# Output projection of a two-layer trunk: third token tile's products moved into the last chunk of the recurrence

### Which function is being tuned?

```
tok, q_mem = rwkv7_mix(x, ...)
mem_out = memory_cross_attention(q_mem, k_mem, v_mem)
mixed = jnp.concatenate([tok, mem_out], axis=-1) @ w_out[1]
x = layer_norm(DEEPNORM_ALPHA * x + mixed, ln1_g[1], ln1_b[1])
scores = jax.nn.sigmoid(x @ w_router)          # first step of the MoE
```

### Which lines change?

The first piece of the projection is done inside the last chunk's z, between its two groups of products, and the pieces after it move up by one place; one more place is used, before the gate of chunk 2. The four places that this and the end of the phase give are taken by tile 2's products (`project_third`, four products each): two calls between the last bonus and the last gate, two behind that gate. `output_projection` then makes only tile 3's products (its argument goes from 2 to 3), turns tile 0 behind them instead of ahead of them, and TensorE's wait for three additions is dropped.

```diff
--- before.py
+++ after.py
@@ -1549,9 +1549,7 @@
                             for k in w_out.ORDER:
                                 last = w_out.product(pe, t, n, k)
                             last.then_inc(made, 1)
-                        if t == 2:
-                            tiles.turn(pe, ln, 0)
-                    pe.wait_ge(added, 3)
+                    tiles.turn(pe, ln, 0)
                 else:
                     pe.wait_ge(w_out.loaded, 16)
                     for t in range(NT):
@@ -1670,7 +1668,7 @@
         w_out = LateOutWeights(K, weights_scope, L, R.bT_kT, R.Tm_W0)
         rwkv_chunks(K, R, j, g2, bases, attend, w_out)
     shared = SharedExpert(K, L)
-    output_projection(K, L, w_out, shared, 2)
+    output_projection(K, L, w_out, shared, 3)
     weights_scope.close()
     return shared
 
@@ -2273,13 +2271,15 @@
                         last = pe.matmul(B[g][:, (h % GH) * P:(h % GH + 1) * P], Xm[:, h, :], W[n % 2][:, h, :], start=True, stop=True)
                     last.then_inc(w6_made, 1)
 
-                def z(c):
+                def z(c, between=None):
                     if c:
                         pe.wait_ge(y_kept, 2 * c)
                         pe.wait_ge(s_done, c)
                     pe.wait_ge(a_kept, NH * (c + 1))
                     for h in range(NH):
                         last = pe.matmul(slot(h), A[:, h, KA_], R.V[:, c, h * HD:(h + 1) * HD], start=(h < 2), stop=(c == 0), skip_group_check=True)
+                    if between is not None:
+                        between()
                     for h in range(NH) if c else ():
                         i, p = heads(h)
                         last = pe.matmul(slot(h), ARv[p, i, c, 0:P], S[c % 2][p, i, :], start=False, stop=True, skip_group_check=True)
@@ -2379,6 +2379,12 @@
                     for i in range(4):
                         w_out.product(pe, i // 2, i % 2, k)
 
+                def project_third(q):
+                    if q == 0:
+                        pe.wait_ge(y_kept, 2 * NT)
+                    for k in w_out.ORDER[4 * (q % 2):4 * (q % 2) + 4]:
+                        w_out.product(pe, 2, q // 2, k)
+
                 pe.wait_ge(loaded, 32)
                 pe.transpose(B[EVEN][:, 0:TILES], offset_rows[:], K.ident[0:TILES, 0:TILES]).then_inc(offset_t, 1)
                 x5(0)
@@ -2389,7 +2395,7 @@
                 pe.wait_ge(offset_made, 1)
                 for c in range(NT):
                     n = c + 1
-                    z(c)
+                    z(c, (lambda: project(0)) if n == NT else None)
                     if n < NT:
                         l_products(pe, n)
                     if c:
@@ -2398,7 +2404,7 @@
                     if c:
                         variances(c - 1)
                     if n == NT:
-                        project(0)
+                        project(1)
                     if n < NT:
                         state(c)
                     y(c)
@@ -2407,10 +2413,12 @@
                     if c:
                         spread_rstd(c - 1)
                         if n == NT:
-                            project(1)
+                            project(2)
                         bonus(c - 1)
                     if n < NT:
                         tw5(n)
+                    if n == NT:
+                        project(3)
                     if c:
                         gate(c - 1)
                     if n < NT:
@@ -2421,17 +2429,19 @@
                                 w6(n, q // 2)
                         if n < NT - 1:
                             turn_tokens(pe, n)
-                project(2)
+                project(4)
                 deviations(NT - 1)
-                project(3)
+                project(5)
                 variances(NT - 1)
-                project(4)
+                project(6)
                 spread_rstd(NT - 1)
-                project(5)
+                project(7)
                 bonus(NT - 1)
-                project(6)
+                project_third(0)
+                project_third(1)
                 gate(NT - 1)
-                project(7)
+                project_third(2)
+                project_third(3)
 
             @block.scalar
             def _(act):
```

### Where does the old version spend its time?

The page is one execution under the profiler, slowest core; times in us unless marked ns, Lnnn a source line. Parts: engine busy times, 40 slices in busy tenths (PEclk is TensorE's granted clock), DMA queues, the critical chain, the costliest instruction groups (busy, mean ns, idle before and its releaser), DMA issues. The chain is left out here.

```text
span 2205.0 us, 32976 instructions
## 1 busy us (share of the span) xinstructions
PE 1921.4 (87%) x11132; PEld 1119.4 (51%) x11133; DVE 799.8 (36%) x2154; ACT 366.9 (17%) x824; POOL 289.0 (13%) x375
## 2 busy tenths in 40 slices
PE   9999999798979797788988679999799888877777
PEld 4575545365545454444443358865356454544443
DVE  3101743532323232225544654524533232222226
ACT  2001631011101010011344322110011010100010
POOL 6000000011111111100016221200011111111110
PEclk9999999899999999999999679998899999999999
DMA  6210121799999999973221110022669999999976
GB/s 230 76 58 22 55 72 61 287 373 421 419 421 388 421 406 422 421 294 126 67 61 54 24 26 1 1 77 100 265 266 400 416 420 392 421 421 421 422 304 271
DMA packets 143416, 540.50 MB, mean 245 GB/s; under 512 B 30814, under 2 KB 68246, under 8 KB 93550
## 3 DMA queue, kind: packets, MB, share of 16 engines
q1 hardware_dynamic: 122030, 489.14, 55.3%
q0 software_dynamic: 21312, 50.37, 6.0%
HBM read 521.06 MB, written 45.61 MB: 257 GB/s over the span
## 5 line engine op out<-in xcount | busy, mean ns | idle before, releaser
L632 PE MATMUL bank<-W,XT 128*64 128x256 f32 x4608 | 529.1, 385 | 104.5 <-DMA W<-in_w_exp_up_dram 50.3
L632 PEld LDWEIGHTS bank<-W,XT 128*64 128x64 f32 x4608 | 352.2, 139 | 302.9 <-DMA W<-in_w_exp_gate_dram 74.8
L667 PE MATMUL bank<-W,ht 128*64 128x512 f32 x1152 | 279.1, 628 | 40.9 <-DMA W<-in_w_exp_down_dram 36.2
L667 PEld LDWEIGHTS bank<-W,ht 128*64 128x64 f32 x1152 | 87.1, 143 | 175.4 <-issue 135.6
L1839 PE MATMUL bank<-XT,rin_w 128*128 128x512 f32 x352 | 160.2, 611 | 0.0
L1142 PE MATMUL bank<-XT,foxw 128*128 128x512 f32 x320 | 137.8, 592 | 0.0
L643 DVE TENSOR_TENSOR gu<-sig,bank 128x256 f32<-128x256 f32 x72 | 30.3, 421 | 280.9 <-ACT sig L639 280.9
L645 DVE TENSOR_TENSOR h<-gu,bank 128x256 f32<-128x256 f32 x72 | 30.4, 422 | 248.6 <-PE bank L632 248.5
L1839 PEld LDWEIGHTS bank<-XT,rin_w 128*128 128x128 f32 x352 | 67.8, 196 | 87.4 <-issue 87.1
L618 ACT ACTIVATE XT<-bank 128x512 f32<-128x512 f32 x74 | 44.2, 597 | 382.1 <-PE bank L610 382.1
L1142 PEld LDWEIGHTS bank<-XT,foxw 128*128 128x128 f32 x320 | 60.6, 190 | 76.4 <-issue 76.4
(11 more groups left out here) (407 smaller groups left out, 2481.5 us busy)
## 6 DMA issues: line engine op xcount, KB each, us to landing
W<-in_w_exp_gate_dram SPq DMA_DIRECT2D x128, 1024.0 KB, 18.6
W<-in_w_exp_up_dram SPq DMA_DIRECT2D x128, 1024.0 KB, 20.6
W<-in_w_exp_down_dram SPq DMA_DIRECT2D x128, 1024.0 KB, 19.1
W<-y_rows SPq DMA_DIRECT2D x8, 2048.0 KB, 14.1
foxw<-in_fox_w_in_dram SPq DMA_DIRECT2D x13, 1024.0 KB, 5.5
rin_w<-in_rwkv_w_in_dram SPq DMA_DIRECT2D x22, 512.0 KB, 4.0
W<-y_rows SPq DMA_DIRECT2D x8, 1024.0 KB, 21.0
w_out<-in_w_out_dram SPq DMA_DIRECT2D x1, 4096.0 KB, 13.1
```

The source lines that it names most:

```text
L632: last = pe.matmul((gate, up)[m][64 * a:64 * a + 64, :], xt[s][:, k, 64 * a:64 * a + 64], K.W[:, w, a, m, k * FE:(k + 1) * FE], start=(k = ...
L667: last = pe.matmul(B[5 + half][64 * a:64 * a + 64, :], ht[:, j, 64 * a:64 * a + 64], K.W[:, w, a, 2, at:at + 512], start=(j == 0), stop=(j ...
```

### How long did it take before?

| | |
|---|---|
| median of 3 runs | 2211.26 us |
| lowest and highest | 2207.89 and 2214.14 us |
| the profiled execution's own time | 2206.76 us |
| its span | 2205.0 us |
| TensorE busy | 1921.4 us (87%) |
| VectorE busy | 799.8 us (36%) |
| ScalarE busy | 366.9 us (17%) |
| granted clock, mean of the span | 0.953 |

### What was expected?

TensorE was taken to bind the chunk phase, busy for 26.47 of 26.50 us. A last root 4.1 us later plus about 1.4 us of lower clock made it 5.5 us slower: 2216.5 us, range 2211 to 2222 us.

### What happened to the run time?

New time over old: 1.0043, so close to no change.

The changed kernel takes 2220.6 us (median of 8 runs, 2217.0 to 2224.4) against 2211.56 us before (8 runs), a ratio of 1.0043 with a 95% interval of 1.0032 to 1.0055: 9 us slower. The profiled execution has a span of 2217.4 us against 2205.0 us.

What follows compares the result with a forecast made beforehand.

Steps and rivals of the forecast that it cites:

- The chunk phase is full: Chunk phase: tile 2's products, about 13.7 us, are not hidden; less 1.1 us of wait, the next phase starts 12.6 us later.
- only VectorE's 8.5 us of waits go: Output projection's phase: VectorE starts 12.6 us later but loses 8.5 us of waits, so tile 3's root comes 4.1 us later.
- TensorE idles until tile 0 is copied: Output projection's phase: TensorE, through with tile 3 near 1524.5 us, idles until tile 0's copy near 1529 us.
- The strongest way to the other side: Logits and turns run at full clock right behind the products, giving back about 5 us, to end near 2210 us.
- What follows shifts unchanged: After the output projection's phase: everything was taken to move by the same delay, with no further gain or loss.
- the clock term: Logits of tiles 0 and 1: earlier, longer idling brings the lower clock there, costing 1 to 3 us, about 1.4.

### Why was the prediction right, and which term was too small?

The main cause of the 9 us: the third tile's products, moved into a phase in which TensorE had next to no idle time, put off the start of all four layer norms by 12.6 us. VectorE's waits for products shrink by 8.2 us in return, so the last norm, and with it the end, comes 4.4 us later at the same clock. The other 4.6 us of the 9 are put down to TensorE's clock: ScalarE's copies stand behind the square roots of these norms, TensorE waits 3.64 us for the first copy, and the low clock then extends over all the logits. With tile 2's products alone moved the kernel took 2221.2 us, the whole loss; with the pieces alone moved 2211.8 us, none. With TensorE's waits filled by unused products the changed kernel took 2211.8 us, 8.8 us less.

In what follows a root is the square root of one tile's layer norm, and the last root is that of tile 3. Parts are counted from the last chunk's z to the start of the output projection's phase, from there to the last root, and from the root to the end of the phase.

- *The chunk phase is full, so the phase behind it starts 12.6 us later (13.7 us of products less a wait of 1.1 us).* Right: from the last z to the next phase it went from 57.22 to 69.82 us in the trace. The changed kernel and its two variants (copies earlier, waits filled) gave the same 69.82 us.
- *In the next phase only VectorE's 8.5 us of waits go, so the last root comes 4.1 us later.* Right within 0.3 us: from the phase's start it came 8.2 us earlier (22.7 instead of 30.9 us). The layer norm's weights, loaded at the start of the phase, held VectorE 3.23 us instead of 2.78. Net 4.4 us.
- *TensorE idles until tile 0 is copied, and the lower clock then costs 1 to 3 us, about 1.4.* The low clock did reach the logits of tiles 0 and 1, as forecast; the size is the term that was too small. In the two traces the part from the last root to the end grew by 2.2 us, from 16.5 to 18.7 us, which is within the 1 to 3. But both of these tails ran mostly at 1.2 GHz, and the tail of before need not: the kernel with the pieces alone moved has the same phase, and its trace shows it at 2.4 GHz throughout. With TensorE's waits filled, which kept 2.4 GHz in both traces, the tail took 11.6 us in both kernels. The kernel before gained 2.3 us of the 4.9 that its slow tail costs in the trace, so its executions do not all seem to have such a tail. The changed one gained 8.8 us, where its trace gives 7.1; the difference is within the noise. So the clock costs the changed kernel about 6.5 us more by these medians, or 4.6 us if the 4.4 us of the norms are taken from the measured 9. The prediction had priced the clock against the one trace of before, whose tail was already slow.
- *The strongest way to the other side: logits and turns at full clock because the products end just before them, which gives back about 5 us, near 2210 us.* It did not come about in the changed kernel. Filled, it came to 2211.8 us, so the end was nearly right, though 8.8 us came back and not 5. The condition was wrong: in both traces in which the products and one turn were followed by a wait of 3.6 to 3.7 us, the first logits ran at the low clock.
- *What follows shifts unchanged.* Right: 659.5 and 659.7 us in the two traces.

The forecast was 2216.5 us, the measured 2220.6 us: within the range, 4.1 us above the forecast. By differences it was 5.5 us against 9.0; of the 3.5 us missing, 0.3 lie in the last root and the other 3.2 in the clock term (4.6 instead of 1.4). The chances leaned the wrong way: being slower by over 0.3%, which is what happened (0.43%), had 0.36, and staying within 0.3% had 0.57.

Two kernels with ScalarE's order changed say where most of the loss can be taken away without extra work. With the copies of tiles 0 and 1 each one root earlier the changed kernel took 2212.9 us, 7.7 us less, and its first logits began 2.9 us earlier at the full clock. The kernel before in the same order took 2208.2 us. So the change still costs 4.7 us in that order, and 2.4 us (4 us by the ratios) with the waits filled. Both agree with the 4.4 us from the traces within their intervals. Only the filled pair compares like with like: both its traces are at 2.4 GHz throughout, while the changed kernel with earlier copies ended at 1.2 GHz.

What is open: how often the clock falls in this tail in each kernel was not counted, and each kernel has one trace. The trace of the kernel with tile 2's products alone moved shows another course than the changed kernel's: the clock was back for the second logits, and the phase took 34.9 us instead of 41.4, while its median is the same. The spans of the two main traces also differ by 5.6 us ahead of the last z. So the split of the 9 us into norms and clock is known to about 2 us.

### What carries over to other kernels?

Work moved ahead of a barrier into a phase whose engine is already full is not hidden: it delays the start of everything behind the barrier. Ask which engine is idle on either side, and whether the one that is left behind (here VectorE, with four norms of 5.5 us) then sets the end. Look at in-order queues for small steps that stand behind a wait they don't need; here the place of two copies was worth 7.7 us in the changed kernel and 3.6 us in the one before. And don't price a low clock against a single trace of before: first find out whether that trace had it too.

### What did the runs show of the hardware?

- The granted clock in the tail had two values, 1.00 and 0.50 of full speed, and the same kind of work had either. The sixteen logit records took 2.00 us at the one and 3.67 us at the other. The two levels are those of the Trainium skill, "TensorE: Matmul & The Clock Gate", Part 1, "What's actually happening" (2.4 and 1.2 GHz); this case's traces agree.
- The same phase with the same short waits (0.7 to 1.0 us ahead of the logits) had a low clock in one trace, the tail of the kernel before with a mean of 0.61, and a high one throughout in another, the one with only the pieces moved.
- A wait of 3.6 to 3.7 us behind the products and a turn was followed by first logits at half speed in both traces that had it (3.67 and 3.68 us). The clock was back for the second logits in one of them (2.00 us) and not in the other (3.67 us). The same section of the Trainium skill's page says of the warm-up that it is "run-variable"; these two traces agree, as the return of the clock varied. With copies one root earlier the waits ahead of the first two logits were 0.73 us and both ran at full speed.
- The last z began at 1440.9, 1446.0, 1446.5, 1447.0, 1447.9, 1449.1, 1450.1 and 1451.9 us in the eight traces, whose work up to there is the same, a spread of 11 us. A difference of 5 us between two spans that lies ahead of the edit need thus be no effect of it; parts counted from a common point of work, as in the table, are steadier (57.22 us in all three traces of kernels with the old chunk phase).
